# An eleven-place ring for expert matrices, unrolled expert programs, and a new order of some transfers in a hybrid encoder layer with experts

**Trace summary.** One profiled execution on the slowest core, in us unless ns is written; L12 is line 12 of the kernel. 1 busy time (PEld: TensorE's weight loads), 2 busy tenths in 40 slices (PEclk: granted clock), 3 DMA queues, 4 the chain that ended last, 5 costly groups with the idle time before them and its releaser, 6 DMA issues.

```text
span 1023.6 us, 11637 instructions
## 1 busy us (share of the span) xinstructions
PE 845.1 (83%) x4600; PEld 519.1 (51%) x4600; DVE 257.7 (25%) x487; ACT 235.5 (23%) x412; POOL 141.9 (14%) x232
## 2 busy tenths in 40 slices
PE   1999997999999997983698878788777877787773
PEld 1777885888889995863233222232222222232231
DVE  2574148445444634237000000000000000000000
ACT  3342236444433432110111111111111111111010
POOL 4010024000000001000222121211112111212110
PEclk9999999999999998995799899899899988989897
DMA  9132212121224337129499999999999999999990
GB/s 291 40 130 83 62 31 92 32 63 33 61 59 148 91 124 279 70 69 417 188 361 401 402 410 403 412 401 412 402 400 412 403 411 401 414 401 412 401 350 12
DMA packets 70323, 255.53 MB, mean 250 GB/s; under 512 B 5891, under 2 KB 30499, under 8 KB 45712
## 3 DMA queue, kind: packets, MB, share of 16 engines
q1 hardware_dynamic: 58496, 230.24, 56.5%
q0 software_dynamic: 10464, 23.74, 8.9%
q10 hardware_dynamic: 1328, 1.05, 0.4%
HBM read 242.82 MB, written 15.86 MB: 253 GB/s over the span
## 4 chain that ended last, share of the span: by engine, by line
PE 55%; DMA 33%; DVE 5%; issue 2%; ACT 1%; POOL 1%; SPq 1%; DVEq 0%; POOLq 0%; ACTq 0%
DMA ring<-in_w_up_dram 29%; PE ps L1341 16%; PE ps L1039 15%; PE ps L1008 4%; PE ps L1009 4%; PE ps L1010 4%; PE ps L1031 3%; PE ps L1361 2%; DMA ring<-in_w_in_dram 2%; DMA gain_ffn<-in_norm_ffn_dram 1%; PE ps L1132 1%; PE ps L1208 1%; PE ps L1185 1%; PE ps L1279 1%; SPq L504 1%
## 5 line engine op out<-in xcount | busy, mean ns | idle before, releaser
L1341 PE MATMUL ps<-ring,xT 128*64 128x512 f32 x1024 | 261.8, 670 | 71.5 <-DMA ring<-in_w_up_dram 66.6
L1341 PEld LDWEIGHTS ps<-ring,xT 128*64 128x64 f32 x1024 | 83.8, 153 | 248.3 <-issue 248.3
L1766 DVE TENSOR_TENSOR hid<-silu,ps 128x256 f32<-128x256 f32 x32 | 13.5, 421 | 471.2 <-ACT silu L948 471.2
L1361 PE MATMUL ps<-ring,hidT 128*64 128x512 f32 x480 | 109.6, 597 | 16.9 <-issue 16.9
L948 ACT ACTIVATE silu<-ps 128x256 f32<-128x256 f32 x32 | 12.3, 384 | 291.2 <-PE ps L1341 291.2
L1039 PE MATMUL ps<-hn_hi,gate_high 128*128 128x288 f32 x256 | 77.1, 301 | 1.5 <-ACT mixedT L882 1.5
L1039 PE MATMUL ps<-hn_lo,gate_high 128*128 128x288 f32 x256 | 75.6, 295 | 0.0
L1039 PE MATMUL ps<-hn_hi,gate_low 128*128 128x288 f32 x256 | 75.5, 295 | 0.0
L1361 PEld LDWEIGHTS ps<-ring,hidT 128*64 128x64 f32 x480 | 37.9, 136 | 67.9 <-issue 67.9
L698 POOL DMA_INDIRECT out_y_dram<-yb,out_rows x32 | 51.3, 1602 | 137.1 <-ACT yb L953 137.1
L1008 PE MATMUL ps<-ring_r,hn_hi 128*128 128x512 f32 (+1 forms) x120 | 48.7, 406 | 12.6 <-DVE ring_r L404 12.6
(11 more groups left out here) (273 smaller groups left out, 1195.9 us busy)
## 6 DMA issues: line engine op xcount, KB each, us to landing
ring<-in_w_gate_dram SPq DMA_DIRECT2D x32, 2048.0 KB, 18.8
ring<-in_w_up_dram SPq DMA_DIRECT2D x32, 2048.0 KB, 23.7
ring<-in_w_down_dram SPq DMA_DIRECT2D x30, 2048.0 KB, 24.3
ring<-in_w_in_dram SPq DMA_DIRECT2D x4, 2048.0 KB, 14.4
gate_raw<-in_w_in_dram SPq DMA_DIRECT2D x16, 512.0 KB, 4.2
ring<-in_w_o_dram SPq DMA_DIRECT2D x2, 2048.0 KB, 7.7
spare<-in_w_down_dram SPq DMA_DIRECT2D x2, 2048.0 KB, 20.3
out_raw<-in_w_pool_out_dram SPq DMA_DIRECT2D x8, 256.0 KB, 4.7
```

Of the source, the lines that this page charges most:

```text
L1341: last = pe.matmul(out, xT[:, odd, k % (KD // 2), k // (KD // 2), :], w[:, k, :, s * F // 2:(s + 1) * F // 2], start=(k == 0), stop=(k == ...
L1361: last = pe.matmul(banks(6 + odd, 0, BANK, SLOTS, s * SLOTS), hidT[:, k % (KF // 2), k // (KF // 2), :], w[:, k, s * HALF_D:(s + 1) * HALF ...
```

**Old kernel.**

- time, median of 3 runs: 1024.33 us (1023.87 to 1026.84)
- the profiled execution: 1025.7 us, span 1023.6 us
- TensorE matmul busy: 845.1 us (83%)
- TensorE weight load busy: 519.1 us (51%)
- VectorE, ScalarE, GpSimd busy: 257.7, 235.5, 141.9 us
- moved by DMA: 255.53 MB, mean 250 GB/s
- chain that ended last: PE 55%, DMA 33%, DVE 5%, issue 2%

**Reference program.**

```python
def trunk_layer(h, ...):
    hn = rms_norm(h, norm_mix)
    u, q, k, v, g_pool, g_sb = split(hn @ w_in)           # w_in: 1024 x 4096
    q = rms_norm(q, q_norm); k = rms_norm(k, k_norm)      # by head, 8 heads of 64
    pool_out = multiscale_pool(u, ...)
    sb_out = stick_breaking(q, k, v, cache)               # 512 cached keys for the sample rows
    merged = sigmoid(g_pool) * (pool_out @ w_pool_out) + sigmoid(g_sb) * (sb_out @ w_sb_out)
    h = h + merged @ w_o
    h = h + hier_moe(rms_norm(h, norm_ffn), ...)          # group of 8 of 32 experts, then 2 of the 8
    return h, k, v, new_pool

def expert(x, e):                                         # w_gate, w_up: 1024 x 512; w_down: 512 x 1024
    return (silu(x @ w_gate[e]) * (x @ w_up[e])) @ w_down[e]
```

**Change tried.** The expert matrices are numbered in the order of use, three for each expert, and go round eleven places: the six ring slots, one place where the attention and pooling rows lay, two where h lies, and two over the router's working tiles. Gate and up no longer lie side by side, so the product reads them with a stride, and where up lies lower in memory it takes the first half of the bank. The request of a place waits for the product that read its last matrix, eleven earlier. Gate and up of expert 0 are requested once h has landed and before the stores of h to y; down 0, all of expert 1 and gate 2 at the end of `w_o`; up 2 and down 2 when h is stored; gate 3 and up 3 at the routing table. The programs of SyncE, GpSimd, ScalarE, TensorE and VectorE for the experts are unrolled where they were loops. At the start q waits until k has landed, and so do the cached keys, the pooling state and the zeros for y's dump rows. The second norm's gain (gain_ffn) is requested after the last attention output, ahead of h. The squares of the second norm are written as bfloat16 (their sums are taken beside), and some tiles move.

```diff
-def expert_slot(kind, odd):
-
-    return 3 * odd + KINDS.index(kind)
-
-
-def expert_count(kind, e, odd):
-
-    first = 0 if kind == "down" else 1
-    return (e - odd) * 8 + 16 * (LOADS[expert_slot(kind, odd)] + first)
+THIRD_SLOTS = [5, 6, 0, 1, 2, 3, 4, 7, 8, 9, 10]
+NT = len(THIRD_SLOTS)
+
+
+def third(kind, e):
+
+    return 3 * e + KINDS.index(kind)
+
+
+def third_slot(kind, e):
+
+    return THIRD_SLOTS[third(kind, e) % NT]
+
+
+def third_count(kind, e):
+
+    slot = third_slot(kind, e)
+    return 16 * ((LOADS[slot] if slot < RING else 0) + third(kind, e) // NT + 1)
...
-        gain_ffn = sb("gain_ffn", [P, D])
-        assert place[0] == region + 2 * 12288
-        behind_gates = place[0]
+        behind_gates = region + 2 * 12288
+        place[0] = behind_gates
         merged_hi = nc.alloc_sbuf_tensor_at("merged_hi", [P, KD, TOK], F32R, offset=behind_gates)
         place[0] += 4 * KD * TOK
         turned = place[0]
         wo_hi = nc.alloc_sbuf_tensor_at("wo_hi", [P, SLOT], F32R, offset=turned)
         place[0] += 4 * SLOT
-        square2 = sb("square2", [P, D])
+        gain_ffn = sb("gain_ffn", [P, D])
+        square2 = sb("square2", [P, D], BF16)
         top = max(top, place[0])
-        place[0] = behind_gates
+        slot_at = [4 * SLOT * i for i in range(RING)] + [u_off - base + 4 * SLOT * i for i in range(NT - RING)]
+        assert base + slot_at[-1] + 4 * SLOT <= 229344
+        place[0] = base + slot_at[9]
...
-        spare = [nc.alloc_sbuf_tensor_at("spare0", [P, KF, D], F32, offset=u_off),
-                 nc.alloc_sbuf_tensor_at("spare1", [P, KF, D], F32, offset=region)]
+        hn2T = nc.alloc_sbuf_tensor_at("hn2T", [P, 2, KD, P], F32, offset=place[0])
...
+        def up_first(e):
+
+            return slot_at[third_slot("up", e)] < slot_at[third_slot("gate", e)]
+
+        def gate_half_of(e):
+
+            return slice(F // 2, F) if up_first(e) else slice(0, F // 2)
+
+        def up_half_of(e):
+
+            return slice(0, F // 2) if up_first(e) else slice(F // 2, F)
+
...
-            after = {"v": k_done, "u": q_done}
+            after = {"q": (slot_loaded[0], 16), "v": k_done, "u": q_done}
...
-                sp.dma_start(ring[:, slot, :].rearrange("p (h n) -> p h n", h=2), long_runs(source)).then_inc(done, 16)
+                at = slot_at[slot] // 4
+                sp.dma_start(whole[:, at:at + SLOT].rearrange("p (h n) -> p h n", h=2), long_runs(source)).then_inc(done, 16)
+
+            def load_third(kind, e):
+                slot = third_slot(kind, e)
+                expert_matrix(kind, e, slot, slot_loaded[slot])
 
             y_rows = y_out.rearrange("(t h) n -> t (h n)", h=2)
-            for kind, e, done in (("down", 3, (g_made, 2 * COLS)), ("down", 0, (p_made, 2 * COLS)),
-                                  ("gate", 0, (o_made, TILES)), ("up", 0, None), ("down", 2, None), ("up", 1, None),
-                                  ("gate", 1, (logits_made, TILES)), ("down", 1, (y_stored, 16 * TILES))):
-                if (kind, e) == ("gate", 0):
-
-                    sp.wait_ge(h_loaded, 16 * TILES)
-                    for t in range(TILES):
-                        n = TOK_ROWS[t]
-                        sp.wait_ge(h_ready, t + 1)
-                        sp.dma_start(y_rows[t * P:t * P + n, :], h[0:n, t, :]).then_inc(y_stored, 16)
-                if (kind, e) == ("down", 1):
-                    sp.wait_ge(hn2_ready, TILES)
-                if done is not None:
-                    sp.wait_ge(*done)
-                if kind == "down" and e < 2:
-                    sp.dma_start(spare[e][:, :, :].rearrange("p (h c) n -> p h (c n)", h=2),
-                                 long_runs(w_down[0, e])).then_inc(spare_loaded[e], 16)
-                else:
-                    slot = expert_slot(kind, e % 2)
-                    expert_matrix(kind, e, slot, slot_loaded[slot])
-
-            def refill(kind, e, odd):
-
-                slot = expert_slot(kind, odd)
-                sp.wait_ge(down_made if kind == "down" else wide_made, e - 1)
-                expert_matrix(kind, e, slot, slot_loaded[slot])
-
-            for e in (2, 3):
-                refill("gate", e, e % 2)
-                refill("up", e, e % 2)
-            with sp.Fori(2, EXPERTS // 2) as it:
-                for odd in range(2):
-                    for kind in KINDS:
-                        refill(kind, it * 2 + odd, odd)
+            sp.wait_ge(g_made, 2 * COLS)
+            sp.wait_ge(p_made, 2 * COLS)
+            sp.wait_ge(h_loaded, 16 * TILES)
+            load_third("gate", 0)
+            load_third("up", 0)
+            for t in range(TILES):
+                n = TOK_ROWS[t]
+                sp.wait_ge(h_ready, t + 1)
+                sp.dma_start(y_rows[t * P:t * P + n, :], h[0:n, t, :]).then_inc(y_stored, 16)
+            sp.wait_ge(o_made, TILES)
+            load_third("down", 0)
+            for kind in KINDS:
+                load_third(kind, 1)
+            load_third("gate", 2)
+            sp.wait_ge(hn2_ready, TILES)
+            sp.wait_ge(y_stored, 16 * TILES)
+            load_third("up", 2)
+            load_third("down", 2)
+            sp.wait_ge(table_out, 1)
+            load_third("gate", 3)
+            load_third("up", 3)
+            for e in range(3, EXPERTS):
+                for kind in KINDS:
+                    i = third(kind, e)
+                    if i < NT:
+                        continue
+                    before = i - NT
+                    sp.wait_ge(down_made if before % 3 == 2 else wide_made, before // 3 + 1)
+                    load_third(kind, e)
...
-            pool.dma_start(y_out[DUMP:DUMP + P, :], zeros[:, 0:HALF_D]).then_inc(dump_zeroed, 16)
 
 
             pool.dma_start(gain_k[:, :], k_norm.to_broadcast([P, HD])).then_inc(consts_loaded, 16)
             pool.dma_start(gain_q[:, :], q_norm.to_broadcast([P, HD])).then_inc(consts_loaded, 16)
-            pool.dma_start(pastk[:, :, :], cache_k.rearrange("(c p) n -> p c n", p=P)).then_inc(pastk_loaded, 16)
-            pool.dma_start(state_rows[:, :], state_pool).then_inc(pastk_loaded, 16)
...
+            pool.wait_ge(slot_loaded[0], 16)
+            pool.dma_start(pastk[:, :, :], cache_k.rearrange("(c p) n -> p c n", p=P)).then_inc(pastk_loaded, 16)
+            pool.dma_start(state_rows[:, :], state_pool).then_inc(pastk_loaded, 16)
+            pool.dma_start(y_out[DUMP:DUMP + P, :], zeros[:, 0:HALF_D]).then_inc(dump_zeroed, 16)
...
+            pool.wait_ge(pv_out, NU)
+            pool.dma_start(gain_ffn[:, :], norm_ffn.to_broadcast([P, D])).then_inc(gain_ffn_loaded, 16)
             pool.wait_ge(p_made, 2 * COLS)
             for t in range(FRAME_TILES):
                 pool.dma_start(h[:, t, :], x_prompt[0, t * P:(t + 1) * P, :]).then_inc(h_loaded, 16)
             pool.dma_start(h[0:SAMP, FRAME_TILES, :], x_sample[0]).then_inc(h_loaded, 16)
-            pool.dma_start(gain_ffn[:, :], norm_ffn.to_broadcast([P, D])).then_inc(gain_ffn_loaded, 16)
...
-            pool.wait_ge(o_made, TILES)
+            pool.wait_ge(logits_made, TILES)
...
-            with pool.Fori(0, EXPERTS // 2 - 2) as it:
-                for odd in range(2):
-                    around(it * 2 + (2 + odd), odd)
+            for e in range(2, EXPERTS - 2):
+                around(e, e % 2)
...
-            def take_gate(e, odd):
+            def take_gate(e, odd, gate=slice(0, F // 2)):
                 act.wait_ge(wide_made, e + 1)
-                act.activation(silu[:, :], ps[:, 2 + odd, 0:F // 2], ACT.Silu).then_inc(silu_done, 1)
+                act.activation(silu[:, :], ps[:, 2 + odd, gate], ACT.Silu).then_inc(silu_done, 1)
...
-            with act.Fori(0, EXPERTS // 2 - 1) as it:
-                for odd in range(2):
-                    take_gate(it * 2 + odd, odd)
-                    take_x(it * 2 + (1 + odd), 1 - odd)
-                    take_down(it * 2 + odd, odd)
-            take_gate(EXPERTS - 2, 0)
-            take_x(EXPERTS - 1, 1)
-            take_down(EXPERTS - 2, 0)
-            take_gate(EXPERTS - 1, 1)
-            take_down(EXPERTS - 1, 1)
+            for e in range(EXPERTS):
+                take_gate(e, e % 2, gate_half_of(e))
+                if e + 1 < EXPERTS:
+                    take_x(e + 1, 1 - e % 2)
+                take_down(e, e % 2)
...
-            def wide(e, odd, slot):
+            def wide(e, odd, gate, up):
 
                 pe.wait_ge(eT_out, e + 1)
-                w = ring[:, slot:slot + 2, :].rearrange("p m (k n) -> p k m n", n=F)
+                rows = whole[:, :].ap[0]
+                lo, step = min(gate, up) // 4, abs(up - gate) // 4
                 for k in range(KD):
                     for s in range(2):
                         out = banks(2 + odd, 0, BANK, SLOTS, s * SLOTS).rearrange("p (m n) -> p m n", m=2)
-                        last = pe.matmul(out, xT[:, odd, k % (KD // 2), k // (KD // 2), :],
```

(61 more changed lines are left out.)

**After the run.** New time over old: 0.9754, so faster.

| | before | changed |
|---|---|---|
| time, median of 4 runs | 1025.24 us (1023.87 to 1026.84; one run more than above) | 1000.13 us (999.45 to 1000.56) |
| ratio | | 0.9754, 95% interval 0.9736 to 0.9771 |
| span of the profiled execution | 1023.6 us | 997.6 us |

The changed kernel is 25.1 us faster; 23 us had been forecast. The forecast had three terms, and each has a place in the trace where it can be read.

What follows compares the result with a forecast made beforehand. The prediction took the expert loop to be bound by DMA, at a share of 1.02. Its terms, 10 + 6.5 + 6.5 = 23 us won, gave 1001 us, between 994 and 1011 us.

Steps and rivals of the forecast that it cites:

- hole in the expert matrices: Before the first expert frees a place: three more matrices requested early cover 13.2 us of idle transfers; about 10 us won.
- h and the gain without the matrices beside them: Second norm: two expert matrices no longer compete with h, gain_ffn comes earlier, TensorE's idle time goes; about 6.5 us won.
- k first: Kernel start: with cached keys and matrix q behind matrix k, some 1.9 MB less lie ahead of it; about 6.5 us.
- No gain in the pace: Expert loop: more ring places cannot speed the steady, DMA-bound pace, only fill holes before it.
- The other side: Expert loop: unrolled programs stall TensorE on instructions under full DMA, adding 45 us, to about 1046 us; chance of slower 0.06.

**Why the prediction came out right, and where its terms were off.**

The main cause of the gain is that the transfers no longer stand idle while the first expert is prepared. The DMA engines set the pace of the expert stage: two experts take 33.3 us before and 33.4 us after, at a DMA share of 1.02 and with TensorE busy 25.5 to 27.3 us. So the time in which they rest at its start is lost. In the 54 us from the end of `w_o` through the first expert they rested 13.5 us before and 1.1 us after. With only eight matrices requested ahead as before the change, instead of eleven, and all else as in the changed kernel, they rested 14.0 us again and the time rose by 11.7 us, from 1000.13 to 1011.79 us.

| term | forecast | from the two traces | with this part undone |
|---|---|---|---|
| hole in the expert matrices | 10 us | 12.4 us | 11.7 us |
| h and the gain without the matrices beside them | 6.5 us | 7.9 us | 8.5 us |
| k first | 6.5 us | 3.4 us | 4.1 us |
| sum | 23 us | 23.7 us | 24.3 us |

Measured in all: 25.1 us. Each part undone is good to about 1 us, and within that the three parts add up, so no large effect of one on another is seen. The last term is the transfer of k, the first weight matrix, with q, the cached keys, the pooling state and the zeros requested behind it.

- **The hole.** The forecast took 13.2 us of idle transfers from two windows and left 3 us, since the first gather would meet full queues. The mechanism held and the remainder was too large: the gather did take longer, 6.75 us against 4.99 us, but only 1.1 us of idle was left, because the last two of the eleven matrices, requested at 476.5 us, kept the engines full until about 496 us, and the first place came free at 496.65 us.
- **No gain in the pace.** That more places would not speed the loop held: the same twenty experts took 333.15 us before and 334.01 us after.
- **h.** h is x, read again for the second norm, and the gain is that norm's weight. The forecast counted the idle time of TensorE that stood behind their transfers, 6.2 us, and put the term at 6.5 us. The first addition to h came 6.1 us sooner after the gates, as counted; the whole stage gained 7.9 us. With this part undone TensorE stood idle for 6.9 us, the granted clock was 0.66 from 400 to 410 us, and after the wait six products took 0.43 us instead of 0.23 us and eight turns 1.97 us instead of 1.09 us: some 2 us, so here the stall cost more than its own length.
- **k first: the term that was mis-sized,** 6.5 us forecast, 3.4 us seen. The step that failed was to divide the bytes no longer ahead of k (1.8 MB, as foreseen) by the mean rate of before. They were the fast ones: by the DMA share they had kept the engines busy for 4.4 us, some 400 GB/s, and with them gone the engines rested 1.0 us more. So the mean rate fell, from 284 to 245 GB/s. The slow bytes were the router's and the pooling constants, which ran beside x and k in both kernels: 0.4 MB, but 2.2 us of all 16 engines for their own packets and 1.2 us more for the packets of SyncE's queue. With these put behind k too, k landed 6.5 us earlier than before the change and the kernel took 996.39 us: the landing that had been forecast, but by a step that the forecast did not have. The Trainium skill, "DMA: Bandwidth & Descriptors", section "Issuing engines are not separate DMA queues", says that transfers started by SyncE, ScalarE or GpSimd run on the same 16 DMA engines and interleave; this run agrees, with 3.1 us for k from requests of GpSimd's queue alone.
- **The other side.** The way to a slower kernel was that unrolled programs make TensorE stall on its instructions under full DMA. They did not: the old kernel unrolled took 1026.17 us, a ratio of 1.0002 (0.9987 to 1.0018). Nor did unrolling win anything by itself; it is the form in which an eleven-place ring, which does not repeat with the pair of experts, was written.

Two terms were too small by 3.8 us together (by the traces) and one too large by 3.1 us; the closeness of 1001 to 1000.13 us is luck in so far as they cancel. Some 1.4 us (25.1 - 23.7) is left to no term. In the two profiled executions, whose spans differ by 26.0 us, the last product with gate and up starts 24.1 us earlier and takes 7.10 us instead of 8.80 us, at a granted clock of 1.00 instead of 0.52 in its first 2 us; both lengths are common in either kernel, so those 1.7 us are probably chance, which no run shows. The other edits (squares in bfloat16, moved tiles, the strided read, GpSimd's later wait) were not run apart; the stride shows no cost, for the product with gate and up takes 6.88 us in both kernels where nothing holds it up.

**What to carry to other kernels.**

Where a stage runs at the pace of its transfers, look for the stretch in which they rest, not for a deeper buffer as such: here three more places were worth the idle time between the last free request and the first release (12.4 us), and nothing in the steady pace. What waits for a full set of transfers is set by all that is requested beside it, so request in the order of use, and count a transfer by the engine time that its packets take and not by its bytes: here 1.8 MB put behind k were worth 3.4 us and another 0.4 MB 3.1 us. Read the bound from the DMA share: the chain called the same wait a transfer in a looped program and "issue" in an unrolled one.

**What the runs showed of the hardware that was not expected.**

- 0.4 MB of constants on GpSimd's queue delayed a 2 MB matrix on SyncE's queue by 3.1 us (20.45 against 17.34 us), as long as some 0.8 MB take at the 265 GB/s of that stretch.
- Unrolling five loops of 32 experts moved the bytes of one instruction queue from 0.43 MB to 0.61 MB (q8, in the pages of the kernel before and of the same kernel unrolled) and could not be seen in the time under a DMA share of 1.02.
- The granted clock after a short wait differed between executions: in the changed kernel TensorE was busy for 1.01 us from 27.5 to 30.0 us and went on at 1.00; with the constants behind k it was busy for 0.74 us from 25.0 to 27.5 us and then had 0.51 until 30.0 us, near the lower level of 1.2 GHz. There 1.6 of the 3.1 us that k had come sooner were gone by the last gates.
